# Expert weights of a decoder layer in two 1 MB transfers each, the first issued at half use of the slot

**Trace summary.** The page is one execution under the profiler, slowest core; times in us unless marked ns, Lnnn a source line. Parts: engine busy times, 40 slices in busy tenths (PEclk is TensorE's granted clock), DMA queues, the critical chain, the costliest instruction groups (busy, mean ns, idle before and its releaser), DMA issues.

```text
span 1340.0 us, 18829 instructions
## 1 busy us (share of the span) xinstructions
PE 1268.4 (95%) x7737; PEld 632.0 (47%) x7737; DVE 404.5 (30%) x973; ACT 168.5 (13%) x392; POOL 14.5 (1%) x16
## 2 busy tenths in 40 slices
PE   8999999999999999998988999898898999999897
PEld 4557778878865334343432434233242443434332
DVE  3434577322524222221221222222121222232212
ACT  0103444431101100000000000000000000000000
POOL 0200000000000000000000000000000000000000
PEclk9999999999999999999999999999999999999999
DMA  9641122103867999999999999999999999999997
GB/s 360 240 161 63 64 89 101 66 3 128 352 274 314 429 426 426 428 427 428 427 427 428 427 428 427 427 427 428 427 427 428 427 427 427 428 428 427 428 426 295
DMA packets 34218, 456.29 MB, mean 341 GB/s; under 512 B 4190, under 2 KB 4574, under 8 KB 6782
## 3 DMA queue, kind: packets, MB, share of 16 engines
q1 hardware_dynamic: 34174, 455.64, 81.4%
HBM read 454.58 MB, written 1.05 MB: 340 GB/s over the span
## 4 chain that ended last, share of the span: by engine, by line
PE 74%; DMA 23%; DVE 1%; issue 1%; ACT 1%; SPq 0%; DVEq 0%
PE banks L1448 70%; DMA arena<-experts 22%; PE banks L1451 3%; DVE arena L1139 1%; DMA arena<-weights 1%; ACT arena L1334 0%; ACT arena L1238 0%; ACT arena L1232 0%; SPq L527 0%; DVE arena L1122 0%; SPq L515 0%; DVE arena L1210 0%; DVE arena L1218 0%; ACT arena L1424 0%; SPq L518 0%
## 5 line engine op out<-in xcount | busy, mean ns | idle before, releaser
L1448 PE MATMUL banks<-arena 128*64 128x512 f32 (+9 forms) x7214 | 1204.2, 440 | 58.8 <-DMA arena<-experts 39.6
L1448 PEld LDWEIGHTS banks<-arena 128*64 128x64 f32 (+4 forms) x7214 | 575.5, 153 | 624.3 <-issue 595.0
L1210 DVE COPY arena<-banks 128x512 f32<-128x512 f32 x32 | 22.1, 692 | 366.3 <-PE banks L1448 366.3
L1176 DVE TENSOR_TENSOR arena<-banks,arena 128x512 f32<-128x512 f32 x64 | 44.1, 689 | 206.0 <-PE banks L1451 206.0
L1426 ACT ACTIVATE arena<-arena 128x256 f32<-128x256 f32 x64 | 26.7, 416 | 571.0 <-DVE arena L1180 571.0
L1451 PEld LDWEIGHTS banks<-arena 128*128 128x128 f32 (+1 forms) x523 | 58.4, 142 | 78.6 <-issue 70.0
L1451 PE MATMUL banks<-arena 128*128 128x128 f32 (+1 forms) x523 | 85.4, 286 | 8.5 <-DMA arena<-vec 5.3
L1424 ACT COPY arena<-banks 128x512 f32<-128x512 f32 x64 | 37.5, 586 | 268.8 <-PE banks L1448 268.8
L1139 DVE TENSOR_TENSOR arena<-banks,arena 128x512 f32<-128x512 f32 x32 | 22.1, 692 | 99.2 <-PE banks L1448 99.2
L1184 DVE SCALAR_TENSOR_TENSOR arena<-arena 128x256 f32<-128x256 f32 x64 | 27.3, 426 | 17.9 <-ACT arena L1426 17.9
L1187 DVE SCALAR_TENSOR_TENSOR arena<-arena 128x256 f32<-128x256 f32 x64 | 27.3, 427 | 2.2
(11 more groups left out here) (167 smaller groups left out, 249.2 us busy)
## 6 DMA issues: line engine op xcount, KB each, us to landing
arena<-experts SPq DMA_DIRECT2D x191, 2048.0 KB, 24.6
arena<-weights SPq DMA_DIRECT2D x21, 2048.0 KB, 8.0
arena<-weights SPq DMA_DIRECT2D x2, 1024.0 KB, 8.9
arena<-experts SPq DMA_DIRECT2D x4, 512.0 KB, 13.5
arena<-x SPq DMA_DIRECT2D x2, 512.0 KB, 4.7
arena<-mem SPq DMA_DIRECT2D x1, 1024.0 KB, 13.7
arena<-x SPq DMA_DIRECT2D x1, 1024.0 KB, 17.5
out<-arena SPq DMA_DIRECT2D x2, 512.0 KB, 2.9
```

What stands on the lines that cost most here:

```text
L1176: eng.tensor_tensor(hb.rearrange("p (g c n) -> p g c n", g=2, c=4), psum[:, 6, :].rearrange("p (c g n) -> p g c n", g=2, c=4), bc(bias, 3, ...
L1210: eng.tensor_copy(osb, psum[:, 7, :]).then_inc(s["bank7_out"], 1)
L1448: return pe.matmul(o, lhsT, rhs, start=start, stop=stop, skip_group_check=True)
```

**Old kernel.**

| what | value |
|---|---|
| time, median of 3 runs | 1340.62 us (1340.34 to 1340.9) |
| the profiled execution's own time | 1341.93 us |
| its span in the profile | 1340.0 us |
| TensorE busy | 1268.4 us, 95% |
| TensorE idle for the experts' weights | 39.6 us |
| VectorE busy | 404.5 us, 30% |
| ScalarE busy | 168.5 us, 13% |
| read from HBM | 454.58 MB |
| mean of one product, 128x512 for the most part | 440 ns |

**Task.**

```python
logits = (t @ router_w + router_b).astype(jnp.float32)
top_v, top_i = lax.top_k(logits, TOP_K)
top_w = jax.nn.softmax(top_v, axis=-1)
gate = jnp.sum(jax.nn.one_hot(top_i, N_EXPERTS, dtype=jnp.float32) * top_w[..., None], axis=1)
for e in range(N_EXPERTS):
    hid = t @ w1[e] + b1[e]
    x_glu = jnp.minimum(hid[:, ::2], SWIGLU_LIMIT)
    x_lin = jnp.clip(hid[:, 1::2], -SWIGLU_LIMIT, SWIGLU_LIMIT)
    act = x_glu * jax.nn.sigmoid(SWIGLU_ALPHA * x_glu) * (x_lin + 1.0)
    out = out + gate[:, e:e + 1] * (act @ w2[e] + b2[e])
```

**Patch.** The load of a first-weights unit is two transfers of 1 MB, each of one half of the columns, with a semaphore of its own. On a reload the first waits for a count that `up` makes after four of its eight products, the second for the count of all eight, as before. `up` waits for both halves before its first product. The second weights, units 4 and 5, are loaded as before.

```diff
+        first_in = [[ctx.enter_context(nc.semaphore(f"first{j}_{w}_in")) for w in ("even", "odd")] for j in TWICE]
...
-            def load(k, e, j):
-
-                sp.dma_start(unit_slots[j][k], ins["experts"][bass.ds(e, 1), j].rearrange("e p n -> (e p) n")
-                             ).then_inc(expert_in[j][k], 16)
+            def load(k, e, j, freed=None, freed_all=None):
+
+                src = ins["experts"][bass.ds(e, 1), j].rearrange("e p n -> (e p) n")
+                if j < W2_AT:
+                    if freed is not None:
+                        sp.wait_ge(*freed)
+                    sp.dma_start(unit_slots[j][k][:, 0:UNIT // 2], src[:, 0:UNIT // 2]).then_inc(first_in[j][k], 16)
+                    if freed_all is not None:
+                        sp.wait_ge(*freed_all)
+                    sp.dma_start(unit_slots[j][k][:, UNIT // 2:], src[:, UNIT // 2:]).then_inc(expert_in[j][k], 16)
+                else:
+                    sp.dma_start(unit_slots[j][k], src).then_inc(expert_in[j][k], 16)
...
                 else:
-                    sp.wait_ge(s["h_full" if j % 2 else "up_half"], (E - ago) * 2 + (j // 2 + 1))
+                    n = (E - ago) * 2 + (j // 2 + 1)
+                    load(k, e, j, (s["up_third" if j % 2 else "up_first"], n), (s["h_full" if j % 2 else "up_half"], n))
+                    return
                 load(k, e, j)
...
                 j = 2 * p + half
-                pe.wait_ge(expert_in[j][k], (it if j in TWICE else E) * 16 + 16)
+                pe.wait_ge(first_in[j][k], it * 16 + 16)
+                pe.wait_ge(expert_in[j][k], it * 16 + 16)
...
+                    if d == 1:
+                        last.then_inc(s["up_third" if half else "up_first"], 1)
                 last.then_inc(s["h_full" if half else "up_half"], 1)
```

More of the change, by code:

```diff
@@ L256 @@
  first_half P_ready PG_ready turned_full PG_full gather_full up_half h_full h_out bank6_out bank7_out x_ready t_ready
- pat_set pat_zero last0_in last1_in last2_in q_half rdiag_done upper_scores a_step a_ready o_half o_full y_full y_left y_right""".split()
+ pat_set pat_zero last0_in last1_in last2_in q_half rdiag_done upper_scores up_first up_third a_step a_ready o_half o_full y_full y_left y_right""".split()
 class Arena:
```

**After the run.** Change in run time: +0.72%.

The kernel takes 1348.8 us (median of six runs, 1348.24 to 1355.09) against 1340.81 us before (six runs, 1340.34 to 1344.01): 1.0072 times the time before, 95% interval 1.0055 to 1.0089. The two medians are 8.0 us apart, a ratio of 1.0060, which lies inside the interval. The profiled execution took 1348.24 us, its span is 1346.3 us.

The account below looks back on a forecast made before the run. The prediction took the full DMA queue at 427 GB/s to bound the kernel: 1340.6 us, less 1.6 for the closed gap, plus 9 for smaller transfers, gave 1348 us, with a range of 1338.5 to 1354.

Parts of the forecast that it names:

- The transfers set the pace, and the earlier issue is worth nothing in the full queue: From 440 to 1300 us the DMA engines are full at 427 GB/s; issuing half a unit earlier only lengthens the queue.
- The earlier issue closes one gap, at the first reload, for -1.6 us: At 431 to 433 us the first reload waits for four products, not eight, 1.76 us earlier; -1.6 us kept to the end.
- Smaller transfers cost +9 us: In the full queue, 120 units come as two transfers with 8 KB rows, a little under 0.08 us a cut: +9 us.
- The way to the other side: Rival: the dip is only the stream's end, a cut costs nothing, the closed gap remains, 1339.0 us; no separate chance given.

**Why the prediction was right, and where its steps were loose.**

The main cause of the 8.0 us: the first weights now move in rows of 8 KB instead of 16 KB, in a stretch of about 890 us in which the sixteen DMA engines are busy throughout. A row is a contiguous piece that a transfer moves for one partition. With one 2 MB transfer for each unit, issued as before the change, but in rows of 8 KB, the kernel took 1350.6 us against 1340.3; with the two 1 MB transfers in rows of 16 KB (even and odd partitions) it took 1340.25 against 1340.18. So the rows carry the loss of about 10 us, and the number of transfers carries none that can be measured. What separates 10 from 8.0 us has the size of a small gain by the early issue, and it is within the spread of the runs.

**The transfers set the pace, and the earlier issue is worth nothing in the full queue: right.** The share of time in which the DMA engines are busy is 1.01 in every window from 440 to 1300 us, before and after (packets that overlap count twice). With the cut kept and the early issue taken out, the rate stayed at 422 to 423 GB/s, and the transfers of 1 MB landed 23.7 us after their issue instead of 25.1. The halves that had been issued early account for most of that, with 23.3 instead of 24.9 us: the earlier issue was spent standing in the queue.

**The earlier issue closes one gap, at the first reload, for -1.6 us: the mechanism fits, the size is not shown and was read too large.** The forecast took the gap from two windows of the trace before, 431 to 433 us, with shares of 0.08 and 0.31, and gave its closing to the early issue alone. In the trace after, the first half of the first reload is issued at 426.84 us and the second at 428.56, so 1.72 us apart, where 1.76 was forecast, and the two windows are at 1.09 and 0.94. But with the late issue and rows of 8 KB they were at 0.65 and 0.95 in one kernel and at 0.98 and 0.95 in another, so these two windows don't show what the early issue did. The closest pair, the change and the kernel with one transfer of 8 KB rows, whose experts began within 0.12 us of each other, moved 418 and 390 GB/s from 425 to 440 us, which makes the early issue worth 1.0 us there. The times go the same way and are too coarse to confirm it: 1348.8 us against 1350.4 us with the cut kept and the early issue taken out, and 1339.1 us against 1340.3 us with the early issue at these four reloads alone, each within its interval.

**Smaller transfers cost +9 us: right in size, in part by luck, and with the cause told loosely.** The cost was 10.1 us in the kernel with the cut and without the early issue.

1. The count. The prediction took 120 cut units and left out the eight of the experts 0 and 1, which are cut as well though their issue isn't earlier; the page after has 256 transfers of 1 MB, 128 units.
2. The price. It took a little under 0.08 us a cut. Measured is 10.1 us over 128 units, 0.079 us. The reading that it came from is the end of the trace before, where the last unit comes in four pieces of 512 KB with rows of 4 KB and the rate dips to 398 GB/s: 0.36 us more for the unit, 0.12 us for each of its three cuts. Whole units in rows of 4 KB measured 25.0 us / 128 = 0.195 us. Nearly half of the dip was thus something else, and most likely the end of the stream, as the prediction had supposed when it took the figure down: the packets of the four pieces lasted 163.1 ns in the mean, no longer than the 163.6 ns of such rows in the full queue. How far to take it down was a judgment and not a reading, and that it came out at 0.08 was luck.
3. What is paid for. The prediction charged "a cut" and named smaller transfers and shorter rows in one breath. At the four pieces both come together, so that reading could not part them. Counted in cuts, the four pieces have three and the change has one; counted in further rows per engine, 24 and 8. The ratio is the same, so the wrong count gave the right figure. With two transfers that keep rows of 16 KB it would have given about 9 us, where the kernel took as long as before (1340.25 us against 1340.18).

The Trainium skill, "DMA: Bandwidth & Descriptors", section "Why small descriptors are slow (HBM only)", has a fixed overhead of about 3 cycles for each packet inside a DMA engine, with the engines' fabric at 850 MHz in the section "Where 436 GB/s comes from". By that, if the cycles are the fabric's and a row counts as a packet, a further row is 3.5 ns, an estimate, and 1024 further rows per engine 3.6 us. The direction agrees with the runs. The size doesn't: they show 8 to 10 ns a row on the time and 13 ns on the packets' own durations, and the measurement decides.

**The way to the other side, that a cut costs nothing and 1339.0 us remain: refuted** for the cut by columns that the change makes, where the cost was 10.1 us. For a cut that leaves the rows at 16 KB and puts the even partitions in one transfer and the odd ones in the other, no cost was measured (1340.25 us against 1340.18).

**What to carry to other kernels.**

Where the DMA queue never ran dry, an earlier issue brought nothing, and the price of a different cut is read from the rate of the full stretch: here 1.1% for rows of 8 KB in two thirds of the bytes, 2.8% for rows of 4 KB. If a tile has to come in parts, cut it so that each partition's contiguous row stays long and each transfer still touches the whole range of partitions; count the rows per engine, not the transfers. Early halves can pay only at the places where the queue is empty. Whether a handful of cut loads there is enough is not shown: with four of them the median fell by 1.2 us, within its interval (0.9977 to 1.0007).

**What the runs showed of the hardware.**

- A transfer that writes only partitions 0 to 63 or only 64 to 127 is far slower than one that writes every second partition of 128: with the same 16 KB rows and the same number of transfers the kernel took 2185.7 us in the one cut and 1340.25 us in the other, and a packet lasted 1192 ns against 615. All engines count as busy in both (shares of 1.01). Both cuts have 64 partitions in a transfer, so their number is not the cause. The two cuts also read different rows of HBM, 1 MB in one piece or every second row of 2 MB, and no run parts what is written from what is read. The Trainium skill, "DMA: Bandwidth & Descriptors", section "Rules for kernel authors", advises against two transfers to disjoint partition halves, because they run on the same sixteen engines one after the other. The advice holds here, but that reason would leave the time where it was, and the time rose by 63%.
- In that slow kernel the halves were slow, and not every transfer. One of 1 MB landed about every 5.1 us (212 GB/s from 396 to 428 us), while the first whole unit of 2 MB behind them, over all partitions, landed in 5.6 us (406 GB/s from 432 to 436 us). The second weights still had a median of 51.3 us from issue to landing, against 24.2 us with the change, as they stand in the same queue behind the halves.
- The completion records of a second transfer cost nothing measurable where the rows stayed at 16 KB: 4604 instead of 2768 records from 440 to 1290 us, 9 ns each at the median, at the same 427 GB/s.
- TensorE's granted clock was lower where it paused for weights: 0.79 on average in the window 1000 to 1100 us of the slow kernel, at 61 us busy, a mixture of the 1.2 and 2.4 GHz levels; the kernel before, at 95 us busy in the same window, had 1.00.
